# Mixture-of-experts kernel: last set's up weights by halves of rows, down products of odd sets by quarters of columns, closing matmuls for x

### What is the reference?

```python
def reference(x, ...):
    for l in range(DEPTH):                       # DEPTH = 2
        h = rms_norm(x, norm1_g[l])
        proj = h @ w_in[l]                       # 1024 x 3072
        ...                                      # differential and stick-breaking attention
        x = x + jnp.concatenate([o_da, o_sb], axis=-1) @ w_out[l]
        h2 = rms_norm(x, norm2_g[l])
        x = x + hierarchical_moe(h2, ...)

# in hierarchical_moe
hg = jnp.einsum('sd,edf->sef', hs, w_gate)       # 32 experts, d = 1024, f = 256
hu = jnp.einsum('sd,edf->sef', hs, w_up)
act = jax.nn.silu(hg) * hu * combine[..., None]
return jnp.einsum('sef,efd->sd', act, w_down)
```

### What was edited?

- Loads: the up weights of the last set come as eight transfers of 512 KB, the first halves of the rows for all four experts and then the second halves; their matmuls wait for the second halves only at the fifth of eight steps. The second column half of the last down matrices comes in two transfers per expert, one for each of the two row groups c.
- Downs of every odd set: the second half of the columns is made in two quarters of 256 columns, the first into its old bank and the second into the bank of the first half. The scatters of the first half of columns stand between the quarters of row group 0. VectorE copies the last quarter, ScalarE the third; ScalarE reports the downs as used after the last quarter.
- x: no scatter closes the sum in a bank any more. After the loop over the sets four matmuls by zeros of four columns close the four banks and alone report them to VectorE and ScalarE. The branch on the last pair falls away.
- Small parts: the matmuls that keep the clock up are wider and fewer, and seven instead of eight semaphore increments stand in each step of one projection.

```diff
+            def load_up_half(l, g, j, half):
+
+                c = slice(half * SLOT // 2, (half + 1) * SLOT // 2)
+                sp_.dma_start(slot(UP_SLOT[g % 2][j])[:, c], w_up_e[set_at[g] * LANES + (l * EXPERTS + j)][:, c])\
+                   .then_inc(up_in[g % 2] if half else last_up_in, 16)
+
             def load_down(l, g, j):
                 at = DOWN_SLOT[g % 2][j]
                 sp_.dma_start(slot(at), w_down_e[set_at[g] * LANES + (l * EXPERTS + j)])\
                    .then_inc(dn_in if j else dn0_in[g % 2], 16)
-            def load_down_half(l, g, j, h):
-                at = slot(DOWN_SLOT[g % 2][j]).rearrange("p (c h d) -> p c h d", c=FC, h=2)[:, :, h, :]
-                sp_.dma_start(at, w_down_h[set_at[g] * LANES + (l * EXPERTS + j), :, :, h, :])\
-                   .then_inc(last_dn_in if h else dn_in, 16)
+            def load_down_half(l, g, j):
+
+                at = slot(DOWN_SLOT[g % 2][j]).rearrange("p (c h d) -> p c h d", c=FC, h=2)[:, :, 0, :]
+                sp_.dma_start(at, w_down_h[set_at[g] * LANES + (l * EXPERTS + j), :, :, 0, :]).then_inc(dn_in, 16)
+
+            def load_down_rows(l, g, j, c):
+
+                at = slot(DOWN_SLOT[g % 2][j]).rearrange("p (c h d) -> p c h d", c=FC, h=2)[:, c, 1, :]
+                sp_.dma_start(at, w_down_h[set_at[g] * LANES + (l * EXPERTS + j), :, c, 1, :])\
+                   .then_inc(last_dn_in[c], 16)
             def projected(l, i):
                 sp_.wait_ge(proj_ps, l * 12 + tile_number(i, TT - 1))
...
                         load_down(l, g + 1, 0)
                         if g + 1 == SETS - 1:
                             sp_.wait_ge(up_used, l * SETS + g)
-                            for j in range(LANES):
-                                load_up(l, g + 1, j)
+                            for half in range(2):
+                                for j in range(LANES):
+                                    load_up_half(l, g + 1, j, half)
                     else:
-                        for h in range(2):
+                        for j in range(1, LANES):
+                            load_down_half(l, g, j)
+                        for c in range(FC):
                             for j in range(1, LANES):
-                                load_down_half(l, g, j, h)
+                                load_down_rows(l, g, j, c)
             def load_next_layer(l):
                 for i in range(3):
...
-            def y_copy(s, n):
-                act.wait_ge(s["dn1_ps"], act.snap(n * LANES))
-                nc.scalar.copy(y[:, HALF:], ps[DN_BANK[1]][:, :]).then_inc(s["y_a"], 1)
+            def y_copy(s, lanes, width=HALF):
+                act.wait_ge(s["dn1_ps"], lanes)
+                nc.scalar.copy(y[:, HALF:HALF + width], ps[DN_BANK[1]][:, 0:width]).then_inc(s["y_a"], 1)
...
                     second_and_further_rounds(act, most, begun, further)
-                    y_copy(more, act.snap(begun))
-                act.wait_ge(first["dn1_ps"], act.snap(n * LANES))
-                act.sem_inc(dn_used, 1)
-                y_copy(first, n)
+                    y_copy(more, act.snap(act.snap(begun) * LANES))
+                if parity:
+                    y_copy(first, lanes, QUARTER)
+                    act.wait_ge(dn_rest_ps, act.snap(pair * LANES + (l * SETS // 2 + 1) * LANES))
+                    act.sem_inc(dn_used, 1)
+                else:
+                    act.wait_ge(first["dn1_ps"], lanes)
+                    act.sem_inc(dn_used, 1)
+                    y_copy(first, lanes)
             for l in range(DEPTH):
                 act.wait_ge(g1_in[l], 16)
...
             def y_copy(s, n):
                 dve.wait_ge(s["dn0_ps"], dve.snap(n * LANES))
                 V.tensor_copy(y[:, 0:HALF], ps[DN_BANK[0]][:, :]).then_inc(s["y_d"], 1)
+
+            def last_quarter(l, pair):
+                dve.wait_ge(dn_rest_ps, dve.snap(pair * LANES + (l * SETS // 2 + 1) * LANES))
+                V.tensor_copy(y[:, HALF + QUARTER:], ps[DN_BANK[0]][:, 0:QUARTER]).then_inc(y_rest, 1)
             begun = counter(dve, "dve_begun")
...
-            V.memset(xa[:, 0, 0:P], 0.0).then_inc(zeros_ready, 1)
+                if parity:
+                    last_quarter(l, pair)
+
+            V.memset(xa[:, 0, 0:HALF], 0.0).then_inc(zeros_ready, 1)
             V.memset(cnt[:, 0:1], 0)
             for g in range(2):
                 V.memset(which[:, SETS - g:SETS - g + 1], int(BIG) - g)
...
                     if l > 0 and i == 1:
-                        place_loop(8)
+                        place_loop(7)
...
-            def keep_clock(n, operand=ident):
+            def keep_clock(n, moving):
                 for _ in range(n):
-                    MM(ps[3][:, 0:P], operand, operand, start=True, stop=True)
+                    MM(ps[3][:, 0:moving.shape[1]], moving[:, 0:P], moving, start=True, stop=True)
...
-                keep_clock(5)
+                keep_clock(2, cst[:, C_ID:C_LT])
...
-            def gate_or_up(n, bank, at, done):
+            def gate_or_up(n, bank, at, done, rest_in=None):
                 for k in range(KC):
                     gathered_in(first, n, k)
+                    if rest_in is not None and k == KC // 2:
+                        pe.wait_ge(up_in[1], rest_in)
                     for j in range(LANES):
                         last = MM(ps[bank][j * SLOTS:(j + 1) * SLOTS, 0:FF], hgT[:, k, j * SLOTS:(j + 1) * SLOTS],
                                   halves[:, at[j], k, :], start=(k == 0), stop=(k == KC - 1))
...
                 if h == 1 and second_half is not None:
-                    pe.wait_ge(last_dn_in, second_half)
+                    for c in range(FC):
+                        pe.wait_ge(last_dn_in[c], second_half)
                 at = [slot(DOWN_SLOT[parity][j]) for j in range(LANES)]
                 for c in range(FC):
                     for j in range(LANES):
...
-            def scatter(s, n, weights, last):
+            def down_quarters(n, second_half):
+
+
+                for c in range(FC):
+                    pe.wait_ge(last_dn_in[c], second_half)
+                    for q, (bank, done) in enumerate(((1, first["dn1_ps"]), (0, dn_rest_ps))):
+                        if q == 1 and c == 0:
+                            pe.wait_ge(first["y_d"], n)
+                            for t in range(TT):
+                                MM(ps[X_BANK[t][0]][:, :], selwT[:, t, :], y[:, 0:HALF], start=False, stop=False)
+                        for j in range(LANES):
+                            at = slot(DOWN_SLOT[1][j])[:, c * D + HALF + q * QUARTER:c * D + HALF + (q + 1) * QUARTER]
+                            last = MM(ps[DN_BANK[bank]][j * SLOTS:(j + 1) * SLOTS, 0:QUARTER],
+                                      actT[:, c, j * SLOTS:(j + 1) * SLOTS], at, start=(c == 0), stop=(c == FC - 1))
+                            if c == FC - 1:
+                                last.then_inc(done, 1)
+
+            def scatter_quarters(l, n, pair):
+                pe.wait_ge(first["y_a"], n)
+                for t in range(TT):
+                    for q in range(2):
+                        if t == 0 and q == 1:
+                            pe.wait_ge(y_rest, pair + (l * SETS // 2 + 1))
+                        MM(ps[X_BANK[t][1]][:, q * QUARTER:(q + 1) * QUARTER], selwT[:, t, :],
+                           y[:, HALF + q * QUARTER:HALF + (q + 1) * QUARTER], start=False, stop=False)
+
+            def close_sums(t, h):
+
+                MM(ps[X_BANK[t][h]][:, 0:LANES], ident, wgt[:, t, EXPERTS:], start=False, stop=True).then_inc(x_ps[t][h], 1)
+
+            def scatter(s, n, weights):
                 for h in range(2):
                     pe.wait_ge(s["y_a" if h else "y_d"], n)
                     for t in range(TT):
-                        mm = MM(ps[X_BANK[t][h]][:, :], weights[:, t, :], y[:, h * HALF:(h + 1) * HALF], start=False, stop=last)
-                        if last:
-                            mm.then_inc(x_ps[t][h], 1)
-
-            def downs_and_scatters(s, n, parity, src, weights, second_half, to_go=None):
-
+                        MM(ps[X_BANK[t][h]][:, :], weights[:, t, :], y[:, h * HALF:(h + 1) * HALF], start=False, stop=False)
+
+            def downs_and_scatters(s, n, parity, src, weights, second_half):
                 pe.wait_ge(s["actT_out"], n)
                 pe.wait_ge(s["selwT_out"], n)
                 down(s, n, parity, src, 0)
                 down(s, n, parity, src, 1, second_half)
-                if to_go is None:
-                    scatter(s, n, weights, False)
-                else:
-                    with pe.If(to_go >= 1):
-                        scatter(s, n, weights, False)
-                    with pe.If(to_go < 1):
-                        scatter(s, n, weights, True)
+                scatter(s, n, weights)
+
+            def odd_downs_and_scatters(l, n, pair, second_half):
+
+                pe.wait_ge(first["actT_out"], n)
```

(57 more changed lines are left out.)

### What does the profiler show before the change?

How to read it: one execution, slowest core, us unless ns; L and a number is a source line. 1 busy time by engine, 2 the same in 40 slices (tenths; PEclk the granted TensorE clock), 3 DMA queues, 4 the chain that set the end, 5 groups by cost and what they waited for, 6 DMA issues and landing times.

```text
span 725.1 us, 12394 instructions
## 1 busy us (share of the span) xinstructions
PE 651.3 (90%) x4764; PEld 371.4 (51%) x4765; DVE 257.7 (36%) x557; ACT 126.3 (17%) x298; POOL 11.0 (2%) x22
## 2 busy tenths in 40 slices
PE   7899999999798995949999999999987989957796
PEld 4378555475545354425345865555644545524252
DVE  0444763254143132213224476531623332312033
ACT  3103342331000000000031035324200000000001
POOL 0002000000000000000030000000000000000000
PEclk9999999999899998879999999999999999979799
DMA  9789435766999999999999631296499999999995
GB/s 318 260 292 355 183 116 225 296 233 277 420 421 400 414 426 421 420 423 423 395 353 394 260 136 54 116 397 230 162 420 419 421 373 423 422 423 421 422 418 208
DMA packets 52599, 239.09 MB, mean 330 GB/s; under 512 B 8208, under 2 KB 8512, under 8 KB 28752
## 3 DMA queue, kind: packets, MB, share of 16 engines
q1 hardware_dynamic: 51984, 238.14, 82.2%
q0 software_dynamic: 576, 0.44, 0.5%
HBM read 237.52 MB, written 1.05 MB: 329 GB/s over the span
## 4 chain that ended last, share of the span: by engine, by line
PE 71%; DMA 17%; issue 4%; SPq 3%; DVE 3%; ACT 1%; DVEq 1%; ACTq 0%
DMA wbuf<-in_w_down 15%; PE bank L1235 12%; PE bank L1434 10%; PE bank L1404 10%; PE bank L1221 8%; PE bank L1379 8%; PE bank L1338 8%; PE bank L1443 6%; PE bank L1415 2%; DMA lamv<-in_lambda_k 2%; PE bank L1346 1%; PE bank L1294 1%; SPq L373 1%; PE bank L1268 1%; PE bank L1314 1%
## 5 line engine op out<-in xcount | busy, mean ns | idle before, releaser
L1235 PE MATMUL bank<-wbuf 128*128 128x512 f32 x256 | 113.1, 596 | 3.4 <-ACT wbuf L547 1.9
L1404 PE MATMUL bank<-wbuf,qkT 128*32 128x256 f32 x2048 | 113.8, 380 | 0.0
L1434 PE MATMUL bank<-wbuf,qkT 128*32 128x512 f32 x512 | 69.9, 692 | 44.3 <-DMA wbuf<-in_w_down 36.2
L1404 PEld LDWEIGHTS bank<-wbuf,qkT 128*32 128x32 f32 x2048 | 64.9, 110 | 52.1 <-issue 10.6
L1379 PE MATMUL bank<-qkT,x_sb 128*128 128x128 f32 x576 | 71.4, 284 | 11.1 <-issue 10.2
L1235 PEld LDWEIGHTS bank<-wbuf 128*128 128x128 f32 x256 | 47.7, 190 | 61.4 <-issue 57.1
L1379 PEld LDWEIGHTS bank<-qkT,x_sb 128*128 128x128 f32 x576 | 68.5, 198 | 14.3 <-issue 14.2
L1434 PEld LDWEIGHTS bank<-wbuf,qkT 128*32 128x32 f32 x512 | 17.9, 124 | 86.6 <-issue 77.3
L1443 PE MATMUL bank<-qkT 128*128 128x512 f32 x128 | 59.2, 605 | 0.0
L1221 PE MATMUL bank<-wbuf 128*128 128x256 f32 x256 | 56.5, 380 | 0.0
L1338 PE MATMUL bank<-wbuf 128*128 128x512 f32 x128 | 56.1, 594 | 0.0
(11 more groups left out here) (208 smaller groups left out, 517.6 us busy)
## 6 DMA issues: line engine op xcount, KB each, us to landing
wbuf<-in_w_gate SPq DMA_DIRECT2D x64, 1024.0 KB, 13.7
wbuf<-in_w_up SPq DMA_DIRECT2D x64, 1024.0 KB, 17.8
wbuf<-in_w_down SPq DMA_DIRECT2D x58, 1024.0 KB, 14.8
wbuf<-in_w_in SPq DMA_DIRECT2D x23, 1024.0 KB, 14.5
wbuf<-in_w_out SPq DMA_DIRECT2D x8, 1024.0 KB, 6.6
wbuf<-in_w_down SPq DMA_DIRECT2D x12, 512.0 KB, 9.4
x_sb<-in_x SPq DMA_DIRECT2D x2, 512.0 KB, 5.1
wbuf<-in_w_in SPq DMA_DIRECT2D x4, 256.0 KB, 5.0
```

What stands on the lines that cost most here:

```text
L1235: last = MM(ps[PROJ_BANK[i][t]][:, :], hT[:, k, t * P:(t + 1) * P], block_rows(i, k), start=(k == 0), stop=(k == KC - 1))
L1404: last = MM(ps[bank][j * SLOTS:(j + 1) * SLOTS, 0:FF], hgT[:, k, j * SLOTS:(j + 1) * SLOTS], halves[:, at[j], k, :], start=(k == 0), stop= ...
L1434: last = MM(ps[DN_BANK[h]][j * SLOTS:(j + 1) * SLOTS, :], src[:, c, j * SLOTS:(j + 1) * SLOTS], at[j][:, c * D + h * HALF:c * D + (h + 1) ...
```

### How long did it take before?

| what | us |
|---|---|
| median of three runs (lowest, highest) | 727.02 (725.91, 727.5) |
| profiled execution, its own time | 726.92 |
| profiled execution, span of the trace | 725.1 |
| PE busy in the span | 651.3 (90%) |
| DVE busy | 257.7 (36%) |
| ACT busy | 126.3 (17%) |
| mean rate of the DMA queues | 330 GB/s |
| share of PE in the chain that ended last | 71% |
| share of DMA in that chain | 17% |

### Did it help?

New time over old: 1.011, so slower.

The changed kernel takes 735.45 us (median of four runs, 732.45 to 736.43) where the kernel before takes 726.61. The ratio is 1.011, 95% interval 1.0081 to 1.0139: slower by 8.8 us, more than the 5.2 us forecast and above the range of 729.0 to 734.0 us. Run again on another occasion beside the kernel before it took 734.44 us against 726.04, a ratio of 1.0103 (1.0054 to 1.0151). The execution with the trace took 732.45 us, span 730.7, so it is the lowest of its four.

The account below looks back on a forecast made before the run. It took TensorE as the bound of what follows the first layer's end. To 727.0 us it added 2.7 us per layer for closing and copies, nothing for the order, less 0.2 us: 5.2 us more, 732.2 us, range 729.0 to 734.0.

Parts of the forecast that it names:

- Closing matmuls and the copies behind them: After each layer's loop: closing about 0.4 us, then VectorE's three copies in a row, first x tile about 2.7 us late.
- That the gap has no price beyond its length: At each layer's end: only the delay of about 2.7 us was counted, with no further cost behind it.
- That the first layer's gap is passed on in full: Next layer's transposes wait for the copies and TensorE bounds what follows: 2.7 us counted, 0.2 us off for transfers.
- The new order: Odd sets: first scatters hide the last set's weight wait, 0.3 us won, copy waits 0.4 us lost per layer; nothing on balance.
- the 0.64 us wait: Last set of each layer: TensorE waits 0.64 us for the second half of the downs, the most finer loads can win.
- The strongest way to the other side: Odd sets' scatters inside the wait and the missing branch save time, x copies partly hidden: 725.5 us; chance of faster 0.06.

### Why was the prediction wrong?

The direction was right and the size was not: the prediction put 5.2 us on the closing matmuls and nothing on balance on the new order, together 732.2 us with an upper bound of 734.0; the change cost 8.8 us and then 8.4 us in a second comparison. The measured loss has one main cause and one smaller one. **The main cause is the closing of the x banks after the loop: with the closing matmuls alone the old kernel took 730.70 us against 726.04, 4.7 us of the 8.4. The second cause is the new order in the odd sets: the changed kernel took 734.44 us, and 731.28 with that order undone, 3.2 us.** The first is clear of noise: its 95% interval is 1.0045 to 1.0096 of the old time, 3.3 to 7.0 us. The second is less certain in size: it is 2.5 us by the ratios, whose intervals overlap, with four runs of the changed kernel against ten. The finer loads and small parts make the remaining 0.6 us (731.28 less 730.70), which the spread does not tell from nothing.

Point by point:

- *Closing matmuls and the copies behind them, forecast as 2.7 us per layer.* The mechanism was right, the size a little high (5.2 us for both layers, of which 4.7 came): the trace of the changed kernel has 2.1 us from the last scatter to the next layer's transposes, where there was no gap before. The prediction let the first copy wait for a whole closing of 0.4 us and counted 2.3 us for the three copies. All four closings took 0.95 us, the first reported after 0.15 us, and the three copies took 1.9 us in a row. With the copies split two and two over VectorE and ScalarE the gap of the old kernel with closing matmuls shrank to 1.0 us, and the kernel took 729.47 us (a ratio of 1.0033 to the old kernel beside it, against 1.0071 with three copies on VectorE). With the new order kept and the closing matmuls taken out, the transposes waited 0.23 us behind the last scatters.
- *That the gap has no price beyond its length.* At the first layer's end it has one in some executions. Behind the 2.1 us in which TensorE had next to nothing to do, its granted clock fell to 0.50 in two of the traces with this gap, and from the last scatter's end to the second tile's projection 20.0 and 20.1 us passed; in three others it stayed at 1.00 and 19.05 us passed in each, against 16.9 us in the old kernel. So a gap of 2.1 us cost 2.2 us or 3.1 to 3.3. Behind the gap of 1.0 us it stayed at 1.00.
- *That the first layer's gap is passed on in full.* It was, as far as the next sets: TensorE ended the first layer 1.03 us ahead of the old trace, was 2.07 us behind it at the second tile's projection and still 2.07 us behind at 541 us, 3.1 us lost at this one place.
- *The new order: 0.3 us won and 0.4 us lost per layer.* This is the step that failed. The prediction named the waits for copies in all four odd sets of a layer, but 0.4 us per layer is 0.1 us a set, and it put nothing on the shorter matmuls. Where no weights are waited for, such a set takes 1.15 us more from its first down to the next set's gates (8.35 us against 7.20, in the second layer's set 3, counted from 0). Of these, 0.60 us are waits for the copies by VectorE and ScalarE; the downs themselves went from 3.57 to 3.85 us, and the scatters from 3.63 to 3.90 for the same columns.
- *What of it reaches the end.* Eight odd sets at 1.15 us would be 9.2 us, and 3.2 came. In a set that is followed by a wait for weights the price can hide in that wait. In the second layer's set 5, after its weights have landed, a part shows: from the first down to the next gates 10.1 and 10.4 us in the two traces of the changed kernel, 9.65 in the old one and 9.0 with the order undone, though the clock was at 0.50 over differing parts of these stretches. In the last set 8.4 us passed from the first down to the last scatter's end against 8.1 before, so the 0.64 us wait that the order was to hide was paid back with 0.3 us on top. In the second layer's set 1 the extra time delays set 2, at whose gates the next transfers are queued. Just before, the transfer queue had run dry in both traces of the changed kernel (162 GB/s from 586 to 590 us in one) and not in the two with the old order and the finer loads, but it had also in the old kernel and in the two with the closing matmuls alone. That the delay passes on there is therefore argued and not shown.
- *That the new order delays the next downs' transfers.* The prediction didn't count it. With the old order and the report of used downs delayed by the same 2.6 us the kernel took 732.63 us, 0.5 to 1.35 us more than without the delay. So TensorE's own time is the better supported cause of most of the 3.2 us; how large the share of the transfers is stays open, for the intervals are as wide as the difference.
- *The strongest way to the other side, that scatters inside the wait and the missing branch save time.* The prediction let the finer loads win up to 0.64 us per layer. With the old order they lengthened the wait for the last down weights to 1.7 to 1.9 us, where it was 0.2 to 0.8 with the loads of before; the new order hid that too and gave back nothing beyond it. But the missing branch matters in another way: with the closing matmuls left out and the branch kept around the new order the kernel took 805.17 us, 70.7 us more than the changed one. 78 instruction packets were loaded instead of 23, and TensorE stood for 41.0 us at the gathers and 38.3 us at the gate and up products with nothing but its own issue as the reason. The closing matmuls, and the 4.7 us they cost, stand in place of a branch that cost far more around this longer piece of the loop.

The Trainium skill, Advanced Engine Details and Errata, section ISA Cache, states a store for instructions of 128 KB on TensorE, in lines of 16 KB, 256 instructions each. The trace agrees as to the size of a line: the packets of the instruction queue are 16.4 KB (1.28 MB over 78). The count more than tripled when the loop grew; that the loop no longer fits the store is inferred from this, and no run here measures it.

### What carries over to other kernels?

When a report moves from the last useful instruction to one behind a loop, look at what ran under the last instructions: here three copies that had been hidden came out in a row, once per layer. A piece of order that helps the last turn of a loop is paid in each turn that shares its code; multiply its waits by the turns before weighing them. And before a branch is put around a doubled loop body, compare the instruction packets in the table of DMA queues: here 55 more of them came with 70.7 us, far more than the 4.7 us that the branch was to save.

### What did the runs show of the hardware?

- TensorE's granted clock fell from 1.00 to 0.50 behind a gap of 2.1 us with next to no TensorE work in two of five traces with this gap, and not in the other three. In the changed kernel it was at 0.50 from about 367.7 to 371.0 us, which cost about 1 us (19.98 us to the second tile's projection against 19.05).
- A doubled piece of code in TensorE's loop took 70.7 us more with 55 more instruction packets, about 1.3 us for each; single waits put down to issue were up to 6.9 us.
- Four f32 columns through a full 128x128 weight matrix are not free: four such matmuls took 0.95 us, eight weight loads among them. Downs of which half the columns were cut into quarters took 3.85 instead of 3.57 us, start to start, for the same columns.
- Up weights in 512 KB transfers of half rows took the sync engine 7.47 us to issue in the last set where 1 MB transfers of the same weights took 1.80 us; how much of it was waiting for room in the queue is not shown. Ahead of the last down weights of the second layer the transfer rate fell for 2 us to 258 to 291 GB/s in three of the four traces with the finer loads, with the DMA engines busy at a share of 0.91 to 0.96; in the fourth, and in the three traces with whole loads, no such dip stands there. Its cause is open.
